# A decoder layer with split-precision products: two column blocks instead of three, another order of copies, no zero filling, and filler products on TensorE

### Which function is being tuned?

```python
sh1, sc1, g1, sh2, sc2, g2 = split(c @ w_ada + b_ada, 6)
h = x * (1 + sc1) + sh1
q, k, v, qi, ki, wi, fl = split(h @ w_in)          # 16 heads of 64; 8 index heads
o = [dsa_topk_attention(...), dilated_attention(...),
     moba_attention(...), forgetting_attention(..., fl + b_forget)]   # 4 heads each
mixed = sum(sigmoid(h @ w_merge_gate[m]) * (o[m] @ w_branch[m]) for m in range(4))
x = layer_norm(ALPHA * x + g1 * (mixed @ w_out))
h2 = x * (1 + sc2) + sh2
# router: top group of 4, top 2 of its 4 experts; 16 experts of width 512
y2 = sum(combine[:, e] * ((silu(h2 @ w_gate[e]) * (h2 @ w_up[e])) @ w_down[e]) for e in range(16))
x = layer_norm(ALPHA * x + g2 * y2)
```

### What was edited?

The columns are cut into two blocks (0 to 3 and 4 to 7). ScalarE copies the index queries out of PSUM before it does the Exp and Ln of the forget gate. The filling of `mixedT` with zeros is removed: the first mixer's products are written to `mixedT` by VectorE directly, and the later ones are added by GpSimd as before. TensorE gets short products of a 128x128 tile of ones with itself, whose result nobody reads: 16 ahead of the first column sums, 20 before the last tile's turn, 20 behind its router, 6 behind the second count, 44 ahead of the first expert's turn and 18 behind it.

```diff
--- before.py
+++ after.py
@@ -44,7 +44,7 @@
 ROWS_X = ROW_W + IH
 NX = ROWS_X - ROW_F
 XT_BANKS = [1, 2, 6, 7, 1, 2, 1, 2]
-BLOCKS = ((0, 4), (4, 6), (6, 8))
+BLOCKS = ((0, 4), (4, 8))
 CH0 = 4
 CHN = 16
 RING = 4
@@ -120,7 +120,7 @@
         o_lo = nc.alloc_sbuf_tensor_at("o_lo", [P, 2, S], F32R, offset=arena_at + 92 * 1024)
 
         ada1_w = [part(at, 2 * kb).rearrange("p (k m n) -> p k m n", k=KC, m=2)
-                  for at, kb in ((0, 16), (16, 8), (32, 8))]
+                  for at, kb in ((0, 16), (16, 16))]
 
         w_o = part(16, 32).rearrange("p (s k n) -> p s k n", s=2, k=KC)
 
@@ -392,9 +391,8 @@
                 sp.wait_ge(ada1_s, i + 1)
                 raw_load(i, w_in[:, :, OFF_QI + P * i:OFF_QI + P * i + P])
             sp.wait_ge(ada1_s, KC)
-            for b in (1, 2):
-                for i in range(KC // 2):
-                    ada1_load(b, i)
+            for i in range(KC // 2):
+                ada1_load(1, i)
             sp.dma_start(rows_dram[0:2], a["alibi"][1:3]).then_inc(rows_out, 16)
             sp.dma_start(rows_dram[3], a["alibi"][0]).then_inc(rows_out, 16)
             for j in range(RING):
@@ -403,7 +401,6 @@
             sp.wait_ge(ada1_s, 2 * KC)
             ada_load(2, 0)
             ada_load(2, 1)
-            sp.wait_ge(ada1_s, 3 * KC)
             sp.wait_ge(rows_out, 32)
             row_load(0, 0)
             row_load(0, 1)
@@ -592,6 +589,9 @@
                     mm = pe.matmul(ps[:], qi_lo[i][:, k, :], h_hi[:, k, :], start=False, stop=(k == KC - 1))
                 return mm
 
+            pe.wait_ge(ada1_s, KC // 2)
+            for i in range(16):
+                pe.matmul(banks[0][:, 0:P], ones[:], ones[:], start=True, stop=True)
             ada1_columns(0)
             pe.wait_ge(x_in, 16)
             for k in range(6):
@@ -602,23 +602,17 @@
                 if i == CH0 - 1:
                     ada1_columns(1)
                 qi_product(i, 0)
-            x_product(1)
-            turn_x(6)
-            turn_x(7)
-            for i in range(CH0):
-                if i == CH0 - 1:
-                    ada1_columns(2)
-                qi_product(i, 1)
-            x_product(2).then_inc(pj_full, 1)
-            qi_product(0, 2).then_inc(qi_full, 1)
-            qi_product(1, 2).then_inc(qi_full, 1)
+            for k in (6, 7):
+                turn_x(k)
+            x_product(1).then_inc(pj_full, 1)
+            qi_product(0, 1).then_inc(qi_full, 1)
             pe.wait_ge(pj_free[0], 1)
             for t in range(ST):
                 mm = pe.transpose(pj[1][:, t * NX:t * NX + NX], soft[ROW_F:ROWS_X, 5, t * P:t * P + P],
                                   eye[ROW_F:ROWS_X, ROW_F:ROWS_X])
             mm.then_inc(pj_full, 1)
-            qi_product(2, 2).then_inc(qi_full, 1)
-            qi_product(3, 2).then_inc(qi_full, 1)
+            for i in range(1, CH0):
+                qi_product(i, 1).then_inc(qi_full, 1)
 
             def split_product(ps, slot, ks=range(KC)):
 
@@ -809,7 +803,7 @@
                     mm = pe.matmul(sc_ps[1][:, E * ST:E * ST + E], ones[:], m_sum[:, ST, :], start=True, stop=True)
                 mm.then_inc(count_full, 1)
 
-            pe.wait_ge(mixed_r, KC * MIXERS)
+            pe.wait_ge(mixed_r, KC * (MIXERS - 1))
             for t in range(ST):
                 out_proj(t, 0)
                 if t:
@@ -821,10 +815,19 @@
                     router(t - 1)
                 else:
                     rows_of(1)
+            def keep_busy(n):
+
+                for i in range(n):
+                    pe.matmul(banks[0][:, 0:P], ones[:], ones[:], start=True, stop=True)
+
             count(0)
+            pe.wait_ge(pj_free[0], PJ_END // 2 + ST)
+            keep_busy(20)
             turn_x1(ST - 1)
             router(ST - 1)
+            keep_busy(20)
             count(1)
+            keep_busy(6)
 
             def expert(slot, e, turn, first=False):
 
@@ -919,7 +922,10 @@
                     for slot in range(2):
                         expert(slot, 2 * g + slot, g)
             with pe.Else():
+                keep_busy(44)
                 sel_turn(0, 0)
+                for i in range(18):
+                    pe.matmul(banks[4][:, 0:P], ones[:], ones[:], start=True, stop=True)
                 pe.wait_ge(hs_lo_r, 1)
                 sel_product(banks[2], 0, 0, 0, range(4)).then_inc(g_used, 1)
                 sel_turn(1, 1)
@@ -956,19 +962,19 @@
                 act.wait_ge(raw_in[i], 16)
                 act.activation(qi_hi[i][:], raw[:, i], ACT.Copy).then_inc(hi_r, 1)
             h_block(1)
-            h_block(2)
             high(CH0, 0)
             high(CH0, 1)
             act.wait_ge(pj_full, 1)
             act.activation(x_t, pj[0][0:ROWS_X, :], ACT.Copy).then_inc(pj_free[0], 1)
 
+            for i in range(CH0):
+                act.wait_ge(qi_full, i + 1)
+                act.activation(qiT[:, i, :], banks[4 + i][:], ACT.Copy).then_inc(qi_out, 1)
+
             act.wait_ge(fg_step, 3)
             act.activation(fgs[:, 1, :], fgs[:, 1, :], ACT.Exp, scale=-1.0).then_inc(fg_ln, 1)
             act.wait_ge(fg_ln, 1)
             act.activation(fgs[:, 1, :], fgs[:, 1, :], ACT.Ln, bias=1.0).then_inc(fg_ln, 1)
-            for i in range(CH0):
-                act.wait_ge(qi_full, i + 1)
-                act.activation(qiT[:, i, :], banks[4 + i][:], ACT.Copy).then_inc(qi_out, 1)
             def index_relu(m):
                 w = P * (m // (IH // 2) + 1) + P
                 act.wait_ge(ix_full, m + 1)
@@ -1169,14 +1175,9 @@
                     h_lower(k - 1)
             h_lower(BLOCKS[0][1] - 1)
             ada1_part(1, range(KC))
-            ada1_part(2, range(KC // 2))
             ada1_of(1)
-            h_lower(4)
-            h_lower(5)
-            ada1_part(2, range(KC // 2, KC))
-            ada1_of(2)
-            h_lower(6)
-            h_lower(7)
+            for k in range(4, KC):
+                h_lower(k)
 
             dve.wait_ge(pj_free[0], 1)
             dve.tensor_scalar(fgs[:, 0, :], x_t[ROW_F:ROW_F + HPM, :], b_f, None, ALU.add).then_inc(fg_step, 1)
@@ -1289,10 +1290,14 @@
                     if c % 2 == 0:
                         dve.wait_ge(gates_r, KC // 2 * n + c // 2 + 1)
                     dve.wait_ge(pj_full, base + 17 + c)
+                    if n == 0:
+                        dve.tensor_tensor(mixedT[:, c, :], pj[c % 2][:], gates[:, c, :], ALU.mult).then_inc(pj_free[c % 2], 1)
+                        continue
                     if c >= 2:
-                        dve.wait_ge(mixed_r, KC * n + c - 1)
+                        dve.wait_ge(mixed_r, KC * n - KC + c - 1)
                     dve.tensor_tensor(gated[:, c % 2, :], pj[c % 2][:], gates[:, c, :], ALU.mult).then_inc(pj_free[c % 2], 1)
-                dve.wait_ge(mixed_r, KC * n + KC)
+                if n:
+                    dve.wait_ge(mixed_r, KC * n)
 
             mixer(0)
             for n in range(1, MIXERS):
@@ -1451,7 +1456,7 @@
             dve.wait_ge(post_in, 16 * 8)
             dve.wait_ge(xres_in, 16)
             dve.wait_ge(grow_r, 2)
-            dve.wait_ge(mixed_r, KC * MIXERS)
+            dve.wait_ge(mixed_r, KC * (MIXERS - 1))
 
             link(dve.memset(m_sum[:, 0, :], 0.0))
             for t in range(ST - 1):
@@ -1582,13 +1587,9 @@
                 pool.tensor_tensor(qi_lo[i][:], raw[:, i], qi_hi[i][:].bitcast(F32), ALU.subtract).then_inc(lo_r, 1)
             low(CH0, 0)
             low(CH0 + 1, 1)
-            pool.wait_ge(pj_full, 1)
-            pool.wait_ge(h_lo_r, KC)
-            pool.memset(mixedT[:], 0.0).then_inc(mixed_zero, 1)
-            pool.wait_ge(mixed_zero, 1)
             pool.wait_ge(half_r, 1)
 
-            def mixer(n, indexer):
+            def mixer(n, indexer=False, first=False):
                 half = PJ0 // 2 + PJN // 2 * n
 
                 def table(j):
@@ -1622,16 +1623,18 @@
                     for head in range(HPM):
                         if behind[head] == j:
                             table(head)
-                for c in range(KC):
+                for c in range(0) if first else range(KC):
                     pool.wait_ge(pj_free[c % 2], half + 9 + c // 2)
                     pool.tensor_tensor(mixedT[:, c, :], mixedT[:, c, :], gated[:, c % 2, :], ALU.add).then_inc(mixed_r, 1)
                 if not indexer:
                     low(CHN * n + CH0 + CHN + 1, CHN + 1)
-                pool.wait_ge(mixed_r, KC * n + KC)
-
-            with pool.Fori(0, 3) as n:
-                mixer(n, False)
-            mixer(3, True)
+                if not first:
+                    pool.wait_ge(mixed_r, KC * n)
+
+            mixer(0, first=True)
+            with pool.Fori(1, 3) as n:
+                mixer(n)
+            mixer(3, indexer=True)
 
             def root(t, turn):
                 pool.wait_ge(var_r, ST * turn + t + 1)
```

(1 more changed line is left out.)

### Where does the old version spend its time?

One profiled execution on the slowest core, in us unless ns is written; L12 is line 12 of the kernel. 1 busy time (PEld: TensorE's weight loads), 2 busy tenths in 40 slices (PEclk: granted clock), 3 DMA queues, 4 the chain that ended last, 5 costly groups with the idle time before them and its releaser, 6 DMA issues.

```text
span 987.7 us, 11562 instructions
## 1 busy us (share of the span) xinstructions
PE 879.8 (89%) x4047; PEld 643.1 (65%) x4047; DVE 568.0 (58%) x958; ACT 436.7 (44%) x710; POOL 325.9 (33%) x191
## 2 busy tenths in 40 slices
PE   2879999999999999999999994299999999999950
PEld 2657777887778777887775553166776776676620
DVE  4756545395447536454344556547666675766527
ACT  1333454425452445335460120566667567666311
POOL 0435244672548452854633102600000000000066
PEclk9999999999999999999999996599999999999975
DMA  8925255264643555337555609469999999999352
GB/s 295 323 103 196 88 174 200 86 180 154 214 155 106 159 197 166 116 86 245 171 193 176 255 1 332 158 233 370 380 393 381 378 393 379 387 380 361 115 183 107
DMA packets 136240, 221.50 MB, mean 224 GB/s; under 512 B 8864, under 2 KB 74740, under 8 KB 135944
## 3 DMA queue, kind: packets, MB, share of 16 engines
q1 hardware_dynamic: 129144, 195.83, 58.0%
q10 hardware_dynamic: 4752, 16.78, 4.3%
q0 software_dynamic: 2304, 8.39, 2.3%
HBM read 206.01 MB, written 23.15 MB: 232 GB/s over the span
## 4 chain that ended last, share of the span: by engine, by line
PE 61%; DVE 12%; issue 10%; POOL 8%; ACT 4%; SPq 3%; DMA 2%; POOLq 0%; DVEq 0%; ACTq 0%
PE bank L898 11%; PE bank L774 6%; PE sc_both L870 6%; PE sc_both L872 6%; PE sc_both L871 6%; PE bank L626 4%; PE bank L628 4%; PE bank L627 4%; DVE arena L1231 2%; POOL arena L1605 2%; DVE best L1229 2%; POOL wlo L1578 2%; PE bank L718 2%; PE bank L860 2%; PE bank L747 1%
## 5 line engine op out<-in xcount | busy, mean ns | idle before, releaser
L1578 POOL TENSOR_TENSOR wlo<-arena,whi 128x1024 fp32r<-128x1024 f32 x64 | 153.4, 2400 | 221.0 <-ACT whi L952 221.0
L626 PE MATMUL bank<-h_hi,whi 128*128 128x512 f32 x448 | 180.8, 403 | 3.1 <-POOL wlo L1578 2.1
L628 PE MATMUL bank<-h_hi,wlo 128*128 128x512 f32 x448 | 175.4, 391 | 0.0
L627 PE MATMUL bank<-h_lo,whi 128*128 128x512 f32 x448 | 175.2, 391 | 0.0
L898 PE MATMUL bank<-arena,bc 128*128 128x512 f32 x256 | 114.3, 600 | 0.8 <-DVE bc L1490 0.8
L1672 POOL DMA_INDIRECT arena<-y_slots,slot_i x8 | 7.7, 957 | 303.7 <-DMA y_slots<-soft 301.9
L872 PE MATMUL sc_both<-w_lo,hs_hi 128*128 128x512 f32 x256 | 101.1, 395 | 0.0
L626 PEld LDWEIGHTS bank<-h_hi,whi 128*128 128x128 f32 x448 | 84.5, 189 | 25.0 <-issue 6.9
L628 PEld LDWEIGHTS bank<-h_hi,wlo 128*128 128x128 f32 x448 | 84.4, 188 | 18.2
L627 PEld LDWEIGHTS bank<-h_lo,whi 128*128 128x128 f32 x448 | 84.7, 189 | 16.0
L1053 ACT ACTIVATE w_hi_u<-arena 128x1024 fp32r<-128x1024 f32 x64 | 62.5, 1048 | 70.8 <-PE sc_both L872 64.0
(11 more groups left out here) (201 smaller groups left out, 1561.1 us busy)
## 6 DMA issues: line engine op xcount, KB each, us to landing
arena<-in_w_exp_gate SPq DMA_DIRECT2D x16, 2048.0 KB, 10.8
arena<-in_w_exp_up SPq DMA_DIRECT2D x16, 2048.0 KB, 10.3
arena<-in_w_exp_down SPq DMA_DIRECT2D x16, 2048.0 KB, 10.2
arena<-in_w_ada SPq DMA_DIRECT2D x40, 512.0 KB, 5.0
arena<-in_w_merge_gate SPq DMA_DIRECT2D x32, 512.0 KB, 3.9
arena<-in_w_in SPq DMA_DIRECT2D x28, 512.0 KB, 4.2
arena<-row_bias SPq DMA_DIRECT2D x16, 640.0 KB, 5.4
x_slots<-in_x SPq DMA_DIRECT2D x16, 512.0 KB, 5.3
```

Source lines behind the costliest of these rows:

```text
L626: pe.matmul(ps[:], whi[:, slot, k, :], h_hi[:, k, :], start=(k == 0), stop=False)
L627: pe.matmul(ps[:], whi[:, slot, k, :], h_lo[:, k, :], start=False, stop=False)
L628: mm = pe.matmul(ps[:], wlo[:, slot, k, :], h_hi[:, k, :], start=False, stop=(k == KC - 1))
L1578: pool.tensor_tensor(wlo[:, slot], raw[:, slot], whi[:, slot].bitcast(F32), ALU.subtract).then_inc(lo_r, 1)
```

### How fast was the old version?

| what | before |
|---|---|
| measured, median of 3 | 990.61 us |
| the profiled execution's own time | 989.75 us |
| its span | 987.7 us |
| mean granted clock of TensorE | 0.952 |
| TensorE busy | 879.8 us (89%) |
| VectorE, ScalarE, GpSimd busy | 568.0, 436.7, 325.9 us |
| granted clock, 44 to 46 us | 0.50 |
| granted clock, 72 to 76 us | 0.50 |
| granted clock, 600 to 640 us | 0.50 |
| last operation on VectorE of the sums of block 2 ends | 42.96 us |
| VectorE's two operations on the forget gate's 4 rows (lines 1184 and 1186) | 2.77 and 3.27 us |

### Did it help?

Change in run time: -0.47%.

The changed kernel takes 985.21 us (median of 5 runs, 983.76 to 986.2), the kernel before beside it 990.19 us: ratio 0.9953, 95% interval 0.9941 to 0.9965. It is 5.0 us faster, where 11.1 us was forecast, and lies just outside the range. The profiled execution took 983.94 us, with a span of 981.7 us and a mean granted clock of 0.971 (before: 0.952).

What follows compares the result with a forecast made beforehand. TensorE was taken as the bound, busy for 89% of the span. 990.6 less 5.3 (start) and 7.0 (routing) gave 978.3; 979.5 us was forecast, as some fillers may miss their gap, range 975.5 to 985.

Steps and rivals of the forecast that it cites:

- can't cover the whole wait for the scatter: Routing: fillers behind the router and the 44 fall short of the scatter wait, so the count is given 0.5 us.
- the second block's sums at 47 us: Start: the larger block's seven accumulations of 1.28 us and two GpSimd collisions put these sums some 4 us later.
- the index products at 70.3 us: Start: index products begin at about 70.3 instead of 73.6 us, 3.3 of the 5.3 us won there.
- The second wait disappears, and so does the half clock behind it: Start: TensorE's 5.16 us wait for index query copies goes; about 10 products at 0.23 instead of 0.43 us, 2 us.
- If the first filler holds the clock there, 3.0 us fall out of the path: Routing, 600 to 644 us: last router 1.69 instead of 3.61 us, the turn before it 0.87 instead of 1.97.
- should bring the clock up ahead of the first expert's gate products: Routing: 18 fillers fit the 5.5 us low-part wait; 14 gate products at 0.23 instead of 0.43 us, 2.8 us.
- The other side: Start and routing: wide block 8 us late, low clock through queries, fillers delaying turn and count; 993 us; slower 0.03.

### Why was the prediction right in its direction and wrong in its size?

The main cause of the measured 5.0 us is the products on ones that nobody reads (the fillers) and that keep TensorE's clock up in its idle times. With the new start but without any fillers the kernel took 989.31 us against 989.57 us before (ratio 0.9994, 0.998 to 1.0009); with them it takes 0.9953 of before (0.9941 to 0.9965). So the fillers are worth 4.1 us by these ratios, and the new start by itself 0.6 us; by the mean spans of the core (987.2 us before, 985.9 without fillers, 982.7 with them) it is 3.1 and 1.4 us. Where the fillers work is read from single profiles, not from a run for each group. The last router's 8 products went from 3.61 to 1.97 us, the second count gained 0.6 us, and the time from the first gate product to the second expert's turn went from 8.4 to 5.6 us; in the kernel without fillers that last time was 6.9 us, so that 1.5 of these 2.8 us came without them as well.

The forecast was 11.1 us. Two costs explain most of the 6.1 us that are missing:

- **The 44 fillers outlast the wait that they fill.** These are the ones ahead of the first expert's turn, the transposes of its gathered rows. The prediction said that the fillers there "can't cover the whole wait for the scatter", and its sum has no cost for them. They covered it and more. They could not begin until 616.98 us, 6.9 us after VectorE had written the largest expert count, took 11.75 us, the first part of it at half clock, and the turn, whose rows had been asked for at 621.41 us, stood behind them until 628.57 us. Without them such a gather took 3.7 us (622.90 to 626.62), so the rows were there at about 625.1 us (an estimate from these two), and about 3.5 us were lost, of which the clock, now full at the turn, gave some back. From the written count to the first gate product the kernels without them need 22.0 to 22.5 us, the changed one 24.8, and three others with them 22.4, 24.5 and 26.1. Taking the 44 out gave 982.43 us (ratio 0.9926), 2.7 us better. The length of one filler matters here: with 56 more of them at the start it turned out that they take 0.23 us each (56 in 12.67 us), not the 0.11 us of a transpose of the same size (8 in 0.87 us) by which that run had been planned.
- **The wide column block costs the start 3 us more than reckoned.** The prediction put the second block's sums at 47 us and the index products at 70.3 us. The sums came at 46.58, the index products at 73.25. The wait ahead of the sums had grown to 7.25 us, and the clock was at half from about 44 to 53.9 us. So the sums took 3.57 us instead of 1.95, and the 12 products of the fourth query, which stand ahead of the turn of column 6, took 4.6 instead of 2.8 us; ScalarE stood still for 2.06 us for that turn. The prediction's sum has no term for this half clock; it let only the lateness of the sums count. With the clock held by 30 more products in this gap the index products started at 70.18 us, as forecast. With three blocks they started at 69.36 us, and the kernel took 981.24 us (ratio 0.9919), 3.4 us better than with two. So the step that failed is a cost put at nothing: the half clock behind the longer wait.

With both taken back (three blocks, no 44) the kernel took 980.11 us (ratio 0.9899), 9.7 us less than the kernel before beside it: most of the gain that was forecast did lie in the order of the copies, the missing zeros and the other fillers together.

The other terms, one by one:

- "The second wait disappears, and so does the half clock behind it": right. 5.16 us of waiting for the query copies fell to none, and 1.9 of the 2.0 us of half clock behind it came back; but the larger block left 0.3 of the 3.3 us by which the index products were to start earlier, so that the start gave 2.2 us and not 5.3. The prediction named two slow VectorE operations ahead of the copies, 2.8 and 3.3 us on 4 rows, "while GpSimd filled mixedT with zeros". Only the second ran beside the filling, and without it took 0.41 us; the first stayed at 2.77 us.
- "If the first filler holds the clock there, 3.0 us fall out of the path": the router's part of them was there to be had, but the 1.1 us of the turn, the transposes ahead of it, were never on the path. VectorE works through the slots of the first pair until 599.04 us and only then forms hT, so that in both kernels the router starts 3.4 to 3.5 us after the turn (600.96 to 604.46, 597.11 to 600.49). The router's own 1.6 us were won, but not always: of the six profiles with this filler, three have the router at 1.96 us and three at 3.6 us.
- That the 18 fillers behind the first turn "should bring the clock up ahead of the first expert's gate products": right, and they do it without the 44. In the run without these, the turn and the fillers began at half clock, and the gate products took 5.6 us, as in the changed kernel. Without any fillers they took 6.9 us.
- The other side that the prediction named (a wide block 8 us late instead of 4, a low clock through the queries, fillers that delay the turn and the count, 993 us) was right in part: the fillers did delay the first expert's turn. But the block's sums came 3.6 us later, the clock was back at full before the 12 products behind them had ended, and the count came 5.6 us earlier than before.

The clock also differs by chance from one execution to the next, and the size of a single profile's difference should not be read too finely. Ahead of the output projection TensorE is idle for 2.17 us in every kernel; the clock fell behind it in three of the eight profiles, that of before among them, and not in that of after, which makes 1.6 of the 6.0 us between the two spans. The Trainium skill, "TensorE: Matmul & The Clock Gate", Part 1: The HAM clock gate, says that the clock has only two levels and that how many products run at the lower one at the start of a kernel differs between runs of the same kernel. These traces agree, and show the like in the middle of a kernel: a product of 512 columns in the split form takes 0.43 or 0.23 us, and behind the same gap the first 8 f32 products of the output projection take 8.80 us in one execution (granted clock down to 0.55) and 7.11 us in another (1.00).

What stays open: why TensorE did nothing for 5.73 us between the second count and the 44 fillers. The profile names no releaser. In the kernel, TensorE there waits for the largest expert count, loads it into a register and branches on it, and the 44 are the first products of the branch that is taken; from the written count to the first of them it took 6.9, 6.4, 4.7 and 4.5 us in the four profiles with the 44. The transfers give a hint: in all five places where TensorE began or began again there (four first fillers, and one stop of 3.07 us inside the fillers), a single packet of 16 KB on a queue that the profile calls "instruction" had started 2.2 to 2.7 us earlier. Such packets come while TensorE works, too, so that this is no proof. The engine may have been waiting for its own instructions; no run tests it. In the kernels without the 44 the same time lies inside the wait for the gathered rows and costs nothing.

Open too is how much of the 3.4 us of the wide block is clock. With the clock held at the start by 30 more fillers the last mixer's products with one column began at 507.86 us, as with three blocks (507.87), against 510.50 us in the changed kernel, so up to there it is the clock. But the 3.0 us of lead at the output projection were lost again at the router and at the 44 fillers, and the kernel took 985.59 us (ratio 0.9953), the same as the changed one.

### What carries over to other kernels?

Filler work is a wait of its own: give it less than the shortest time of the gap, at the slower clock, and count from when the engine can really begin; here 18 products just ahead of the work that needs the clock brought it up without the 44 at the beginning of the wait. Price a filler from the same kind of product in the same type, not from a transpose. Merging two small stages into a larger one can lengthen the wait ahead of it (here from 4.30 to 7.25 us); if the clock falls in this wait, everything that stands behind it in the engine's order pays too, also what feeds other engines.

### What did the runs show that was not expected?

- An f32 product of a 128x128 tile with 128 columns appears as two records and takes 0.23 us at full clock (56 in 12.67 us); a transpose of the same size is one record and takes 0.11 us (8 in 0.87 us). The Trainium skill, "FP8 and Floating Point Precision", TensorE Precision Notes, has true FP32 in four passes through the array. The trace agrees in size: 8 products of f32 with 512 columns take 6.96 us, 0.87 each, one of the split kind 0.23, so 3.8 times.
- The clock fell with TensorE busy all the time. Behind 16 products with one column each (1.95 us) it went to half at 184 us in the execution without fillers, with a mean of 0.65 of full in the 2 us after that, with no idle time recorded before it. The same happened at 515 us of this execution and at 510 us of the one with three blocks; in the eight profiles the other 29 of 32 passes of this place (four mixers in each) ran on at full clock.
- Fillers that depend on nothing still stopped. In the execution with 30 more at the start the 44 paused for 3.07 us after the first four, with TensorE waiting for nothing that the profile shows.
